# Cached attention of a hybrid decoder layer: keys turned on VectorE, float32 products in four column tiles, scores one batch ahead of the values

### What does this kernel compute?

```python
def diff_attend(q, q_pos, k_segs, v_segs, kpos_segs, lam):
    scale = HEAD_DIM ** -0.5
    scores = []
    for k, kp in zip(k_segs, kpos_segs):
        s = jnp.einsum('bqhcd,bkhcd->bhcqk', q, k, preferred_element_type=jnp.float32) * scale
        causal = kp[None, :] <= q_pos[:, None]
        scores.append(jnp.where(causal[None, None, None], s, NEG_INF))
    p = jax.nn.softmax(jnp.concatenate(scores, axis=-1), axis=-1)
    w = p[:, :, 0] - lam * p[:, :, 1]
    ...
    # sum over the segments: einsum('bhqk,bkhe->bqhe', w, v)
```

### What does the change do?

Keys and values are no longer split into two fp32r parts; the products are float32. The keys are turned by DVE's own transpose, which turns 32x32 blocks, one instruction for each slot of four pages (128x2048), into four further ring slots (KT0 to KT3). Because only blocks are turned, the queries are laid out once (`Qs`) so that a product over four 32-row groups, with 32 columns for each head, gives the scores of that head for four quarters of the positions. PE writes each head's scores to a group of 32 PSUM partitions of its own, so four products with 32 stationary columns each stand in four column tiles. The weights are scaled by PE products with a pattern, turned by DVE, and the products with the values stand again in four column tiles, one for each page of a slot. Sums, maxima and the placing of rows are rewritten to fit.

The order on PE for batch b is now: denominators and scaled weights of b, scores of b + 1, values of b, placing of b. POOL issues all values, SP the keys. The loops over batches are written out. The slots of the weights behind the attention move (`w_glu` and three branch weights to slots 0 to 3, where the keys were; the others to 8 to 11 and 4), and the experts' chunks go to slots 5, 6, 7, 0, 1, 2, 3, 8, 9, 10, 11, 4.

```diff
-RING += [(f"K{s}", s, 4, NB) for s in range(4)] + [(f"V{s}", 4 + s, 0 if s in V_BY_POOL else 4, NB) for s in range(4)]
-RING += [("w_glu", 8, 1, 1), ("w_bs0", 9, 1, 1), ("w_bs1", 10, 1, 1), ("w_ba0", 11, 1, 1), ("w_ba1", 0, 1, 1)]
-RING += [(f"w_out{k}", 1 + k, 1, 1) for k in range(4)]
+RING += [(f"K{s}", s, 4, NB) for s in range(4)] + [(f"V{s}", 4 + s, 0, NB) for s in range(4)]
+RING += [(f"KT{s}", 8 + s, 0, 1) for s in range(4)]
+RING += [("w_glu", 0, 1, 1), ("w_bs0", 1, 1, 1), ("w_bs1", 2, 1, 1), ("w_ba0", 3, 1, 1), ("w_ba1", 8, 1, 1)]
+RING += [(f"w_out{k}", (9, 10, 11, 4)[k], 1, 1) for k in range(4)]
...
+            for b in range(NB):
+                sample_exps(b)
+                sample_pv_copy(b)
...
-                pages_of(pool, "V", cv, j, V_BY_POOL)
+                pages_of(pool, "V", cv, j)
...
+            def sample_scores(b):
+                for s in range(4):
+                    pe.wait_ge(freed[SLOT[f"K{s}"]], free_at(f"K{s}", b + 1))
...
+                for e in range(4):
+                    for h in range(H):
+                        mm(S[32 * h:32 * h + 32, :], Qs[:, b, h, e, :], KT[:, :, 4 * h + e, :], e == 0, e == 3)
...
+            def sample_values(b):
+                pe.wait_ge(k_wt, b + 1)
+                if b:
+                    pe.wait_ge(k_o, b)
+                for pg in range(NPG):
+                    s, g = pg // 4, pg % 4
+                    if g == 0:
+                        pe.wait_ge(s_vpool[s], 64 * (b + 1))
+                    last = mm(O[32 * g:32 * g + 32, :], wT[:, pg, :], ring[:, SLOT[f"V{s}"], g * 512:(g + 1) * 512],
+                              s == 0, s == 3 and g > 0)
...
+            for b in range(NB):
+                sample_weights(b)
+                if b + 1 < NB:
+                    sample_scores(b + 1)
+                sample_values(b)
+                sample_place(b)
...
+            def turn_keys(b, s):
+                wait_loaded(v, f"K{s}", b)
+                if b:
+                    v.wait_ge(k_scored, b)
...
+                nc.vector.transpose(ring[:, SLOT[f"KT{s}"], :], slot(f"K{s}")).then_inc(freed[SLOT[f"K{s}"]], 1)
...
+            for b in range(NB):
+                more = b + 1 < NB
+                sample_max(b)
+                if more:
+                    turn_keys(b + 1, 0)
+                sample_norm(b)
+                if more:
+                    turn_keys(b + 1, 1)
+                sample_turn(b)
+                if more:
+                    turn_keys(b + 1, 2)
+                    turn_keys(b + 1, 3)
+                if b:
+                    sample_add(b - 1)
```

More of the change, by code:

```diff
@@ L105, in constants @@
     put("causal", causal)
[L108 to L113, removed]
+    m = np.full((H, KVQ, 2, NS, 2 * NSMP - NS), NEG)
+    for q in range(NS):
+        m[:, 0, :, q, NSMP - NS:NSMP - NS + q + 1] = 0
+    put("newmask", m.reshape(P, 2 * NSMP - NS))
+    row = np.arange(P)
+    head, quarter, comp, query = row // 32, row // 8 % 4, row // 4 % 2, row % 4
+    pat = np.zeros((P, KVQ, NSMP))
+    pat[row, quarter, 4 * head + query] = 1
+    put("pattern", pat)
+    put("first", comp == 0)
+    put("second", comp == 1)
+    put("sameq", (head[:, None] == head[None, :]) & (row[:, None] % 8 == row[None, :] % 8))
+    place = np.zeros((P, H, 60))
+    inner = row % 32
+    ok = inner < 16
+    place[row[ok], inner[ok] // 4, 28 + inner[ok] % 4] = 1
+    put("place", place)
     put("ones", np.ones((P, 128)))
@@ L1118, in _ @@
-            pe.wait_ge(s_newkv, 1)
-            batch(0, None)
-            with pe.Fori(1, NB) as i:
-                batch(i, pe.snap(i - 1))
-            pe.wait_ge(s_ex, NB)
-            pe.wait_ge(s_do, NB - 1)
-            exps_turn()
-            for pg in range(NPG):
-                values(NB - 1, pg)
-            new_values()
-            pe.wait_ge(s_oS, NB)
-            out_turn()
-            pe.wait_ge(s_do, NB)
-            b = dbank()
-            for h in range(H):
-                last = tr(b[0:NSMP, h * P:(h + 1) * P], oTs[:, h, :])
@@ L1136, in _ @@
-            last.then_inc(dve_full, 1)
+            queries_copy()
+            pe.wait_ge(k_prep, 1)
+            sample_scores(0)
+            for b in range(NB):
[4 more added lines that the diff above has]
+                sample_place(b)
+            pe.wait_ge(k_acc, NB)
+            for s in range(4):
+                pe.sem_inc(freed[SLOT[f"KT{s}"]], 1)
             wait_loaded(pe, "w_glu")
@@ L1147, in _ @@
                 b = dbank()
[L1148 to L1149 removed]
+                if t == 2:
+                    last = tr(b[:, 0:P], osum)
+                else:
+                    for h in range(H):
+                        last = tr(b[:, h * n:(h + 1) * n], ot[0:n, t, h * P:(h + 1) * P], n)
                 last.then_inc(dve_full, 1)
@@ new lines, in sample_prepare @@
+            def sample_prepare():
+                for c in (mcol, wTn):
+                    nc.vector.memset(c, 0.0)
+                nc.vector.memset(knT, 0.0)
+                step(nc.vector.memset(Qs, 0.0))
+                step(TT(sgn, sc[:, 11:12], C("second"), ALU.mult))
+                step(TT(sgn, sgn, C("first"), ALU.add))
+                nc.vector.transpose(knT[0:NSMP].rearrange("p c t -> p (c t)"), qk[0:NSMP, 1, 2, :])
+                v.wait_ge(k_rep, 1)
+                step(nc.vector.transpose(QT.rearrange("p h e b q -> p (h e b q)"), M2[0]))
+                for a in range(KVQ):
+                    rows_ = slice(32 * a, 32 * a + 32)
+                    for e in range(4):
+                        o = a * QC + e // 2 * NS
+                        ins = CP(Qs[rows_, :, :, e, o:o + NS], QT[rows_, :, e, :, :].rearrange("p h b q -> p b h q"))
+                ins.then_inc(k_prep, 1)
```

430 lines of the change are left out of this document (131 added, 299 removed).

### Where does the old version spend its time?

The page is one execution under the profiler, slowest core; times in us unless marked ns, Lnnn a source line. Parts: engine busy times, 40 slices in busy tenths (PEclk is TensorE's granted clock), DMA queues, the critical chain, the costliest instruction groups (busy, mean ns, idle before and its releaser), DMA issues.

```text
span 1782.2 us, 21928 instructions
## 1 busy us (share of the span) xinstructions
PE 1493.8 (84%) x6889; PEld 687.5 (39%) x6889; DVE 624.6 (35%) x1247; ACT 369.5 (21%) x707; POOL 88.3 (5%) x154
## 2 busy tenths in 40 slices
PE   3989756688888798899998999999998999999870
PEld 2537534566676463433332222222232222222220
DVE  1366786688788622511111111111111111111104
ACT  1104223477677501100000000000000000000001
POOL 0000001011001000000000000000000000000003
PEclk7999876789889899799999999999999999999995
DMA  9220024377876823499999999999999999999974
GB/s 387 73 95 1 0 82 154 113 248 247 254 239 197 330 83 115 191 384 419 417 419 417 420 416 419 417 419 419 417 420 416 419 416 420 418 419 418 416 325 138
DMA packets 128560, 535.59 MB, mean 301 GB/s; under 512 B 20625, under 2 KB 21362, under 8 KB 92658
## 3 DMA queue, kind: packets, MB, share of 16 engines
q1 hardware_dynamic: 106914, 493.00, 69.8%
q0 software_dynamic: 10896, 35.27, 5.6%
q10 hardware_dynamic: 10720, 6.95, 1.3%
HBM read 519.30 MB, written 15.88 MB: 300 GB/s over the span
## 4 chain that ended last, share of the span: by engine, by line
SPq 41%; PE 32%; DVE 13%; issue 6%; DMA 4%; ACT 2%; ACTq 0%; DVEq 0%; POOLq 0%; POOL 0%
PE psum L887 27%; SPq L487 23%; SPq L485 18%; PE psum L890 5%; DMA ring<-in_w_in 2%; DMA ring<-in_w_down 2%; DVE keys_low L1585 1%; DVE values_low L1589 1%; DVE ring L1596 1%; DVE ring L1471 1%; DVE arena L1847 1%; DVE ring L1472 1%; DMA ring<-expert_rows,rowi 0%; ACTq L640 0%; DVE ring L1449 0%
## 5 line engine op out<-in xcount | busy, mean ns | idle before, releaser
L887 PE MATMUL psum<-ring,arena 128*64 128x512 f32 (+3 forms) x3472 | 861.3, 597 | 83.0 <-DMA ring<-in_w_down 49.0
L887 PEld LDWEIGHTS psum<-ring,arena 128*64 128x64 f32 (+2 forms) x3472 | 263.3, 140 | 641.2 <-issue 397.0
L887 PE MATMUL psum<-arena 128*64 128x512 f32 (+5 forms) x972 | 242.3, 578 | 45.2 <-ACT ring L608 30.2
L1789 DVE TENSOR_SCALAR arena<-psum 128x512 f32<-128x512 f32 x33 | 22.8, 692 | 392.1 <-PE psum L887 392.1
L887 PEld LDWEIGHTS psum<-arena 128*64 128x64 f32 (+2 forms) x972 | 93.8, 162 | 170.1 <-issue 115.4
L887 PE MATMUL psum<-arena,ring 128*128 128x288 f32 x480 | 128.0, 429 | 14.6 <-DMA ring<-in_w_in 9.0
L770 ACT ACTIVATE arena<-psum 128x512 f32<-128x512 f32 x34 | 20.4, 599 | 515.9 <-PE psum L887 515.9
L890 PE MATMUL psum<-cst,ring 128*128 128x128 f32 (+1 forms) x640 | 93.3, 296 | 35.2 <-DVE keys_low L1585 21.5
L887 PEld LDWEIGHTS psum<-arena,ring 128*128 128x128 f32 x480 | 95.8, 202 | 45.6 <-DMA ring<-in_w_in 13.0
L1804 DVE COPY arena<-psum 128x512 f32<-128x512 f32 x33 | 22.8, 692 | 241.7 <-PE psum L887 241.7
L890 PE MATMUL psum<-cst,arena 128*128 128x128 f32 (+2 forms) x455 | 67.4, 285 | 40.2 <-DVE arena L1326 15.3
(11 more groups left out here) (249 smaller groups left out, 935.8 us busy)
## 6 DMA issues: line engine op xcount, KB each, us to landing
ring<-in_w_gate_up SPq DMA_DIRECT2D x264, 1024.0 KB, 20.9
ring<-in_w_down SPq DMA_DIRECT2D x132, 1024.0 KB, 25.2
ring<-in_cache_k SPq DMA_DIRECT2D x128, 256.0 KB, 3.0
ring<-in_cache_v POOLq DMA_DIRECT2D x64, 256.0 KB, 4.2
ring<-in_cache_v SPq DMA_DIRECT2D x64, 256.0 KB, 3.0
expert_rows<-arena POOLq DMA_DIRECT2D x66, 128.0 KB, 5.5
ring<-in_w_in SPq DMA_DIRECT2D x8, 1024.0 KB, 23.5
ring<-in_w_gate SPq DMA_DIRECT2D x8, 1024.0 KB, 21.4
```

Of the source, the lines that this page charges most:

```text
L887: return nc.tensor.matmul(out, lhsT=a, rhs=b, start=start, stop=stop, skip_group_check=True)
L1789: TS(gg, gate_half, LIMIT, None, ALU.min).then_inc(e_g, 1)
```

### How long did it take before?

| what | value |
|---|---|
| median of 3 runs (lowest to highest) | 1790.78 us (1787.35 to 1791.5) |
| the profiled execution | 1784.04 us |
| its span, first to last instruction | 1782.2 us |
| busy share PE / PEld / DVE / ACT / POOL | 84% / 39% / 35% / 21% / 5% |
| moved by DMA, mean rate over the span | 535.59 MB, 301 GB/s |

### What did the forecast say?

In the cached attention nothing is full; PE, DVE and ACT hold one another up. First scores at 340.4, first values 370.4, six periods to 515.6, stage end 545.1: 66.3 us off 1784.0, plus 6.7, 1724 us; range 1692 to 1785.

### What happened to the run time?

Change in run time: -4.4%.

| | before | changed |
|---|---|---|
| median | 1789.07 us (1786.9 to 1791.5, 4 runs) | 1710.59 us (1708.58 to 1713.93, 4 runs) |
| profiled execution | 1784.04 us | 1713.93 us |
| first product of the gate behind the attention | 611.46 | 536.26 |

The changed kernel takes 0.9563 of the time of the one before, 95% interval 0.9539 to 0.9586: 78 us faster. The prediction said 66 us. The gate starts 75.2 us earlier. Run once more, the changed kernel took 1709.39 us with the gate at 532.35, so the place of the gate differs by some 4 us from execution to execution, and smaller differences of it say nothing.

A forecast was written before the change was run, and what follows sets the result against it.

The forecast's parts named there:

- The start: Start of the cached attention: DVE arrives at 321.2, preparation to 331.2, four key turns 9.2 us, first scores from 340.4.
- Key turn and column tiles: Per key turn of 128x2048 on DVE 2.3 us; per PE round of four products in four column tiles 0.87 us.
- slow turns: Rival: key turns on DVE at half the pace assumed (4.4 us), 53 us more, 1777; chance 0.10.
- pairs: Rival: PE runs only two column tiles at a time, each round 0.87 us more, 46 more in all, 1770; chance 0.14.
- serial tiles: Rival: PE runs the four tiles one after another, 3.48 us a round, 1909, slower by 118; chance 0.06.
- Scores: One batch's scores on PE: 5.6 us at full clock, 8.1 with half clock for the first 5 us.
- the new keys: Part of a batch's scores on PE: 16 products as 32 short records, 2.0 us, 2.1 with their hand-over.
- The period: From the end of one batch's values to the next, summed over copy, exponentials, turns, scores and values: 24.2 us.
- What was late next: Value pages: last slot there 26.2 us after the values' start, wanted at 26.8, 0.6 to spare.
- The end: Last batch: its pages decide, landed at 541.7, then 1.9 and 1.5 us; stage ends at 545.1 against 611.5.
- Behind the stage: After the attention: the gate's shift carries one to one to the kernel's end, experts unchanged at 418 GB/s.
- The last step of the sum: From profiled execution to median: 1784.0 less 66.3 is 1717.7, median taken 6.7 us above it, so 1724.

The follow-up runs named there:

- Run 3: Changed kernel with a batch's cached score products ordered head by head instead of the four heads in turn; median 1735.07 us, 0.9715 of the kernel before.
- run 9: Changed kernel with value pages loaded by half and the last value slot issued by ACT instead of GpSimd; period 20.95 us, gate 511.4, total not compared.
- run 2: Changed kernel with each key turn taking half its slot (128x1024 instead of 128x2048); gate at 525.7, period 22.7 us, total not compared.
- run 1: Changed kernel with the last value slot (four of sixteen pages a batch) issued by ACT instead of GpSimd; median 1697.01 us, 0.9511 of the kernel before.

### Why was the prediction right, point by point?

*The start.* Forecast 340.4 for the first scores, measured 339.00. The 16 copies took 2.55 in all instead of 4.0.

*Key turn and column tiles.* 2.3 taken, 2.276 measured; a round 0.87 taken, 0.86 to 0.91 measured. The two costs that no row showed were right, and by them the rivals of slow turns, of pairs and of serial tiles fell.

*Scores.* 8.1 taken, 5.2 to 6.5 measured over the eight batches, 5.97 in the first batch above. The mis-sized term is the new keys: 2.0 taken by the spacing of short products, but the 32 records ran in four tiles in 0.48. Half clock at their start was right; at the values the clock was full where no page was waited for.

*The period.* My sum was 24.2. The same sum in the batch from 404.67 on is 5.97 + 4.45 for the values + 0.6 copy + 1.05 to the sum of the exponentials + 1.0 to the pattern's end + 2.2 + 0.7 + 4.4 for the turns + 0.4 = 20.8, which runs 3 and 9 confirm with 20.5 and 20.6. The scores' size accounts for 2.1 of the 3.4 that are missing, the rest are tenths.

*What was late next.* I left 0.6 us between pages and their use, by a landing of 4.2, and held 347 GB/s to be under what the engines carry. With a chain of 20.6 the pages were the longer path: landings of 5.8 (above) behind GpSimd's 19.7 us of issues, on DMA engines with a share of 1.01. The mean period was 23.3. So the number 24.2 came out near 23.3 by luck, through two errors of opposite sign, a chain too long by 3.4 and pages that came 2.5 later than it, and the step "the chain sets the period" failed. With the measured chain the prediction's own figures already make the pages late: the last value slot is there 26.2 after the values' start and would be wanted at 20.8 + 2.6 = 23.4.

*The end.* From the last but one values to the gate I had 29.5 us, measured 32.6 (503.62 to 536.26). The pages are hardly to blame: the last issue is at 527.04, it lands in 3.11, and the last round starts at 530.20, 26.6 after the values' start where 26.1 was reckoned. But behind its waits for these pages PE runs at a granted clock of 0.50, and the last round and the new values take 3.6 us instead of 1.9:

```profile
530.20 1.93 PE L814 MATMUL psum<-ring,arena 128*32 128x512 f32 x8 [2.34 <-DMA ring<-in_cache_v]
531.91 1.91 PE L814 MATMUL psum<-arena 128*32 128x512 f32 x2
```

Copy, placing and sum took 2.4 instead of 1.5. In sum: 1.4 at the start, 5.4 up to the first values, 5.2 in six periods, less 3.1 at the end, 8.9 us earlier than forecast.

*Behind the stage* the shift was carried as forecast: the branches start 14.5 us after the gate, 14.0 before, and the experts move 418 GB/s. The last step of the sum did not hold: 6.7 us were added from the profiled execution to the median, and the changed kernel's median lies 3.3 below its profiled execution. That is 10 of the 13 us between 1724 and 1710.59.

*What stays open.* No run takes back one part of the change alone. Run 3 shows that taking the four column tiles by turns, instead of head by head, is worth some 24 us, and run 2 that shorter turns give little in the middle of the stage; how the 75 us at the gate are shared among the float32 products, the turns on DVE and the new order is not shown.

### What carries over to other kernels?

When a change halves the work on three engines, reckon the stage's bytes against the highest rate a trace shows before summing the chain: here the 375 GB/s of the earlier trace rows would have given 22.4 us a batch and the 386 measured later give 21.7, and none of the six runs that cut issues, turns, clock or order with all bytes loaded came below 21.8. A sum that lands near the measured time is no proof of the path it was summed along; take one term away and see whether its time comes off. Where two limits lie within 10% of one another, relieving the one gives only the distance to the next.

### What did the runs show of the hardware that was not expected?

- Block turns on DVE: 128x2048 float32 in 2.276 us, 128x1024 in 1.213, 128x512 from PSUM in 0.66.
- Short float32 products in four column tiles: 32 records in 0.48 us, 0.015 each, where 128-column ones took 0.167, those at a granted clock of 0.50.
- With four products of one column tile in a row, 32 records took 20 steps of PE, against 8 in turn: products of the next tile, further back in the queue, still overlap with them.
- Pages of 256 KB move at 384 to 388 GB/s at a DMA share of 1.04, keys of 256 KB with halved pages of values at 306 to 314 at 0.92 to 0.93, chunks of 1 MB at 418 at 1.02.
- In run 1 ACT makes three issues in 2.41 us, about 1.0 apart; SP's eight in 8.48 are 1.06 apart, GpSimd's 1.23.
